# Split fp32r products for the attention scores, a VectorE shuffle for the rotary swap, absolute values on ScalarE, fp32r masks, and another order of ScalarE's work in the first gathered tiles

**Trace summary.** The page is one execution under the profiler, slowest core; times in us unless marked ns, Lnnn a source line. Parts: engine busy times, 40 slices in busy tenths (PEclk is TensorE's granted clock), DMA queues, the critical chain, the costliest instruction groups (busy, mean ns, idle before and its releaser), DMA issues.

```text
span 1927.9 us, 17953 instructions
## 1 busy us (share of the span) xinstructions
PE 1675.3 (87%) x5216; PEld 909.8 (47%) x5216; DVE 1263.9 (66%) x3048; ACT 501.6 (26%) x1268; POOL 876.4 (45%) x718
## 2 busy tenths in 40 slices
PE   7999999899998898887897798789779879887786
PEld 5777777688885443333333333333333323333332
DVE  8655647532338777767776676777667776777766
ACT  3333433301112332222222232222222222222221
POOL 3434437677766454434443433443334344334441
PEclk9999999999999999999999999999999999999999
DMA  5111112223436999999999999999999999999995
GB/s 212 64 46 65 65 55 71 93 77 114 140 119 276 376 423 422 422 423 422 423 423 422 423 423 423 422 423 424 415 416 422 423 419 420 416 421 417 403 418 229
DMA packets 94252, 603.05 MB, mean 313 GB/s; under 512 B 10720, under 2 KB 12000, under 8 KB 27232
## 3 DMA queue, kind: packets, MB, share of 16 engines
q0 software_dynamic: 73728, 536.90, 67.0%
q1 hardware_dynamic: 20448, 65.27, 9.6%
HBM read 600.04 MB, written 2.10 MB: 312 GB/s over the span
## 4 chain that ended last, share of the span: by engine, by line
DMA 44%; PE 37%; DVE 10%; issue 5%; ACT 3%; POOL 1%; SPq 0%; DVEq 0%; POOLq 0%; ACTq 0%
DMA region_a<-in_uv,ids 32%; PE bank L1058 10%; DMA rows_m<-in_uv,ids 6%; PE bank L657 6%; PE bank L658 6%; PE bank L659 6%; DMA rows_x<-in_uv,ids 5%; DVE region_a L1829 2%; PE bank L1029 2%; ACT region_b L1281 1%; PE bank L755 1%; PE bank L713 1%; PE bank L739 1%; POOL region_a L575 1%; PE bank L729 1%
## 5 line engine op out<-in xcount | busy, mean ns | idle before, releaser
L1058 PE MATMUL bank<-region_a,region_b 128*128 128x512 f32 x1360 | 652.4, 619 | 134.1 <-ACT region_b L1281 133.7
L575 POOL DMA_INDIRECT region_a<-in_uv,ids x340 | 357.3, 1051 | 504.2 <-PE bank L1058 428.6
L1829 DVE CUSTOM_DVE_ANT_0 region_a<-region_a,oT 128x1024 f32<-128x1024 f32 x340 | 416.5, 1226 | 233.4 <-DMA region_a<-in_uv,ids 232.8
L1058 PEld LDWEIGHTS bank<-region_a,region_b 128*128 128x128 f32 x1360 | 254.9, 195 | 506.0 <-issue 263.5
L1281 ACT ACTIVATE region_b<-const,act_w 128x128 f32<-128x128 f32 x510 | 176.8, 394 | 819.1 <-DVE act_w L1764 819.1
L1058 PE MATMUL bank<-rows_x,region_b 128*128 128x512 f32 x344 | 173.9, 642 | 48.6 <-ACT region_b L1281 48.6
L1058 PE MATMUL bank<-rows_m,region_b 128*128 128x512 f32 x344 | 168.3, 625 | 28.9 <-ACT region_b L1281 28.6
L657 PE MATMUL bank<-xT_hi,w_hi 128*128 128x512 f32 x416 | 171.8, 413 | 8.6 <-DVE xT_lo L1374 6.0
L520 POOL TENSOR_SCALAR w_hi<-region_a 128x1024 fp32r<-128x1024 f32 x63 | 68.2, 1082 | 225.1 <-PE bank L659 181.5
L659 PE MATMUL bank<-xT_hi,w_lo 128*128 128x512 f32 x416 | 165.0, 397 | 0.0
L658 PE MATMUL bank<-xT_lo,w_hi 128*128 128x512 f32 x416 | 164.7, 396 | 0.0
(11 more groups left out here) (243 smaller groups left out, 2089.5 us busy)
## 6 DMA issues: line engine op xcount, KB each, us to landing
region_a<-in_w_mix SPq DMA_DIRECT2D x35, 512.0 KB, 3.3
region_a<-in_w_gate SPq DMA_DIRECT2D x24, 512.0 KB, 5.9
region_b<-in_w_query SPq DMA_DIRECT2D x8, 1024.0 KB, 9.0
region_a<-in_w_out SPq DMA_DIRECT2D x15, 512.0 KB, 3.6
region_b<-in_w_br SPq DMA_DIRECT2D x24, 256.0 KB, 2.7
region_a<-in_uv,ids POOLq DMA_INDIRECT x340, 18.1
region_b<-in_xT SPq DMA_DIRECT2D x8, 256.0 KB, 5.0
region_a<-in_x SPq DMA_DIRECT2D x2, 1024.0 KB, 7.0
```

What stands on the lines that cost most here:

```text
L575: pool.indirect_dma_start(row_slot(n), None, uv_d, bass.IndirectOffsetOnAxis(ap=ids[:, t, e:e + 1], axis=0)).then_inc(row_loaded[n % RING] ...
L1058: mm = pe.matmul(VSUM[t % 2][c][:, :], diag[:, n % RING, :], row_slot(n)[:, D + c * 512:D + (c + 1) * 512], start=(e == 0), stop=(e == TOP ...
L1829: ins = dve.tensor_tensor_reduce(row_slot(n)[:, 0:D], row_slot(n)[:, 0:D], x1[:, t, :], 1.0, 0.0, ALU.mult, ALU.add, hid[:, t, e:e + 1])
```

**Timings so far.**

- time, median of 3 (lowest to highest): 1928.83 us (1927.72 to 1933.83)
- the profiled execution's own time, and its span: 1929.91 us, 1927.9 us
- mean granted TensorE clock: 0.969 of full speed
- PE busy over the span: 1675.3 us, 87%
- DVE, ACT, POOL busy: 1263.9, 501.6, 876.4 us
- the four mixer rounds: about 31 to 352 us of the span
- the same stretch: PE, DVE, ACT busy of 321 us: 309.4, 193.4, 118.6 us
- the gather, 700 to 1800 us: DMA engines busy throughout, 421 GB/s

**Computes.**

```python
# stick-breaking attention, 8 heads of 64
z = einsum('bhqd,bhkd->bhqk', q_blk, k) * scale
log_one_minus = where(causal, log_sigmoid(-z), 0.0)
rest = cumsum(log_one_minus, reverse=True) - log_one_minus
a = where(causal, exp(log_sigmoid(z) + rest), 0.0)
# differential attention, 4 heads of two 64-wide maps; the first 16 of each 64 dims are rotated
rot = concatenate([x1 * cos - x2 * sin, x2 * cos + x1 * sin], -1)
s = where(key_pos <= qpos, einsum('bhmqd,bhmkd->bhmqk', q_blk, k) * scale, -inf)
p = softmax(s)
attn = p[:, :, 0] - lam * p[:, :, 1]
# expert layer: 8 heads, 16 experts each, gathered rows of u and v
h = einsum('bcd,bced->bce', xb, u)
out = einsum('bce,bced->bcd', gelu(h) * g, v)
```

**Modification.** The score products of both attentions become three fp32r products of high and low parts. The high parts are rounded by ScalarE, the low parts are left by VectorE. The rotary swap becomes a shuffle of VectorE within 32 partitions. The absolute value ahead of the softplus moves from VectorE to ScalarE. The masks are converted to fp32r once. The units are 12 instead of 14 and stand in another order around the stick blocks; in the first two tiles of the gather ScalarE and TensorE take some small pieces in another order, and one gathered row waits less.

```diff
-UNITS = [SBQ, SBK, SBV, DFQ, "turn_sb", DFK, "swap_q", "swap_k", DFV, MXQ, "turn_df", MXK, MXV, "turn_mx"]
+UNITS = [SBQ, SBK, SBV, DFQ, "turn_sb", DFK, DFV, MXQ, "turn_df", MXK, MXV, "turn_mx"]
...
+PARTNER = [(r + HALF) % ROPE if r < ROPE else r for r in range(32)]
...
-                    if first and e == RING - RING_A:
+                    if first and e == RING - RING_A + 1:
                         pool.wait_ge(mix_done, NT - 1)
...
-                if seg in ("swap_q", "swap_k"):
-                    raw = UNITS.index(DFQ if seg == "swap_q" else DFK)
-                    pe.wait_ge(unit_used, i * NU + raw + 1 + 2)
-                    mm = pe.matmul(out[:, :], swap_perm, df_raw[seg == "swap_k"], start=True, stop=True)
-                    mm.then_inc(unit_done, 1)
-                    return
...
-                pe.matmul(out[:, 0:WIDTH[kb]], sb_kT[r, kb * P:(kb + 1) * P], sb_qT[r, kb * P:T],
-                          start=True, stop=False)
+                q, k = ([m[j][r, :] for m in (sb_hi, sb_lo)] for j in range(2))
+                triple(out[:, 0:WIDTH[kb]], [m[:, kb * P:(kb + 1) * P] for m in k], [m[:, kb * P:T] for m in q],
+                       start=True, stop=False)
                 pe.matmul(out[:, 0:P], masks[:, 0, :], masks[:, 1, :], start=False, stop=True).then_inc(z_ready, 1)
...
-                pe.matmul(SCORE[n % 2][:, 0:w], df_raw[0][r, t * P:w], df_raw[1][r, 0:w], start=True, stop=False)
+                q, k = ([hi_lo[j][r, :] for hi_lo in (df_hi, df_lo)] for j in range(2))
+                if t == 0 and m == 0:
+                    pe.wait_ge(df_split, i * 2 + 2)
+                triple(SCORE[n % 2][:, 0:w], [part_[:, t * P:w] for part_ in q], [part_[:, 0:w] for part_ in k],
+                       start=True, stop=False)
                 pe.matmul(SCORE[n % 2][:, t * P:w], masks[:, 0, :], masks[:, 2, :],
                           start=False, stop=True).then_inc(score_ready, 1)
...
                 project(i, 7)
-                project(i, 8)
                 stick_block(i, 0, 0)
                 stick_block(i, 0, 1)
+                project(i, 8)
                 project(i, 9)
-                project(i, 10)
                 stick_block(i, 0, 2)
                 stick_block(i, 0, 3)
-                project(i, 11)
-                project(i, 12)
+                project(i, 10)
                 stick_block(i, 1, 0)
                 stick_block(i, 1, 1)
-                project(i, 13)
+                project(i, 11)
                 stick_block(i, 1, 2)
                 stick_block(i, 1, 3)
                 stick_sum(i)
...
+            def round_sb(i, j):
+                act.wait_ge(unit_done, i * NU + j + 1)
+                act.activation(sb_hi[j][:, :], PROJ[j][:, :], ACT.Copy, scale=(QSCALE, 1.0)[j]).then_inc(sb_rounded, 1)
+            def round_df(i, j):
+                act.wait_ge(roped, i * 2 + j + 1)
+                act.activation(df_hi[j][:, :], df_raw[j], ACT.Copy).then_inc(df_rounded, 1)
...
-            def softlog(i, a, blocks=()):
-                act.wait_ge(abs_ready, i * 2 + a + 1)
-                act.activation(soft_log[a], soft_log[a], ACT.Exp).then_inc(act_step, steps.add())
-                for kb in blocks:
-                    save_z(i, a + 1, kb)
+            def softlog(i, a):
+                act.wait_ge(z_copied, i * 2 * NT + (a + 1) * NT + 2)
+                act.activation(soft_log[a], sb_aT[a], ACT.Abs).then_inc(act_step, steps.add())
+                act.wait_ge(act_step, steps.value())
+                act.activation(soft_log[a], soft_log[a], ACT.Exp, scale=-1.0).then_inc(act_step, steps.add())
                 act.wait_ge(act_step, steps.value())
                 act.activation(soft_log[a], soft_log[a], ACT.Ln, bias=one).then_inc(softlog_ready, 1)
...
-                softlog(i, 0, (0, 1))
+                softlog(i, 0)
+                save_z(i, 1, 0)
+                save_z(i, 1, 1)
                 save_z(i, 1, 2)
                 save_z(i, 1, 3)
+                round_df(i, 0)
                 softlog(i, 1)
-                for a in range(2):
-                    for kb in range(NT):
-                        stick_weights(i, a, kb)
+                for kb in range(NT):
+                    stick_weights(i, 0, kb)
+                round_df(i, 1)
+                for kb in range(NT):
+                    stick_weights(i, 1, kb)
                 for t in range(NT):
-                    for j in range(3):
-                        softmax_exp(i, t, j)
+                    softmax_exp(i, t, 0)
+                    softmax_exp(i, t, 1)
+                    if ahead and 0 < t < 3:
+                        round_sb(i + 1, t - 1)
+                    softmax_exp(i, t, 2)
...
                 if g == 4 and weighed:
+                    root(3)
                     copy_tile_queries(2)
+                if g == 5 and not weighed:
                     copy_tile_scores(2)
-                if g == 5 and not weighed:
-                    root(3)
                     copy_x1T(3)
-                if g == 7 and not weighed:
+                if g == 7 and weighed:
                     copy_tile_queries(3)
-                if g == 7 and weighed:
+                if g == 8 and weighed:
                     copy_tile_scores(3)
...
+                if seg in (SBQ, SBK):
+                    j = u
+                    dve.wait_ge(sb_rounded, i * 2 + j + 1)
+                    dve.scalar_tensor_tensor(sb_lo[j][:, :], src[:, :], (QSCALE, 1.0)[j], sb_hi[j][:, :].bitcast(F32),
+                                             ALU.mult, ALU.subtract).then_inc(unit_used, 1)
+                elif seg == DFQ:
+                    dve.tensor_scalar(df_raw[0], src[:, :], QSCALE, None, ALU.mult).then_inc(unit_used, 1)
...
-                elif seg in ("swap_q", "swap_k"):
-                    raw = df_raw[seg == "swap_k"]
-                    dve.tensor_tensor(swapped, src[:, :], rope_sin, ALU.mult).then_inc(unit_used, 1)
-                    then(dve.tensor_tensor(raw, raw, rope_cos, ALU.mult))
-                    dve.wait_ge(unit_used, i * NU + u + 1 + 2)
-                    then(dve.tensor_tensor(raw, raw, swapped, ALU.add))
...
+            def evicted(i, seg):
+                dve.wait_ge(unit_used, i * NU + UNITS.index(seg) + 1 + 2)
+            def swap_halves(j):
+                then(dve.stream_shuffle(df_turned[j], df_raw[j], PARTNER))
+                then(dve.tensor_tensor(df_turned[j], df_turned[j], rope_sin, ALU.mult))
+            def add_turned(j):
+                raw = df_raw[j]
+                then(dve.tensor_tensor(raw, raw, rope_cos, ALU.mult))
+                dve.tensor_tensor(raw, raw, df_turned[j], ALU.add).then_inc(roped, 1)
+            def rest_of_df(i, j):
+                dve.wait_ge(df_rounded, i * 2 + j + 1)
+                dve.tensor_tensor(df_lo[j][:, :], df_raw[j], df_hi[j][:, :].bitcast(F32),
+                                  ALU.subtract).then_inc(df_split, 1)
...
+            dve.tensor_copy(masks[:, :, :], masks_raw[:, :, :])
...
-            def take_abs(i, a):
-                dve.wait_ge(z_copied, i * 2 * NT + (a + 1) * NT + 2)
-                dve.scalar_tensor_tensor(soft_log[a], sb_aT[a], -1.0, sb_aT[a], ALU.mult, ALU.min).then_inc(abs_ready, 1)
...
             def stick_part(i):
+                evicted(i, DFQ)
                 unit(i, 5)
-                unit(i, 6)
+                swap_halves(0)
+                add_turned(0)
                 add_softplus(i, 0)
                 round_softplus(0)
                 rest_of_softplus(0)
+                evicted(i, DFK)
+                unit(i, 6)
+                swap_halves(1)
                 unit(i, 7)
-                take_abs(i, 1)
-                unit(i, 8)
+                add_softplus(i, 1)
                 add_z(i, 0, 0)
                 add_z(i, 0, 1)
-                add_softplus(i, 1)
+                unit(i, 8)
+                round_softplus(1)
+                rest_of_softplus(1)
                 unit(i, 9)
-                unit(i, 10)
-                round_softplus(1)
                 add_z(i, 0, 2)
                 add_z(i, 0, 3)
-                rest_of_softplus(1)
-                unit(i, 11)
-                unit(i, 12)
+                add_turned(1)
+                rest_of_df(i, 0)
+                unit(i, 10)
                 add_z(i, 1, 0)
                 add_z(i, 1, 1)
-                unit(i, 13)
+                unit(i, 11)
                 add_z(i, 1, 2)
                 add_z(i, 1, 3)
+                rest_of_df(i, 1)
```

More of the change, by code:

```diff
@@ L69 @@
 LATER_BEGUN = {12: (0, 1), 13: (2, 3), 14: (4, 5), 15: (6, 7)}
+ROPE, HALF = HD // 4, HD // 8
+PARTNER = [(r + HALF) % ROPE if r < ROPE else r for r in range(32)]
 SCORES = 5 * NT
@@ L86 @@
 CAUSAL = sum(WIDTH)
-C_IDENT, C_TRI, C_ONES, C_PERM = 0, P, 2 * P, 3 * P
-C_INV = 4 * P
+C_IDENT, C_TRI, C_ONES = 0, P, 2 * P
+C_INV = 3 * P
 C_SIGN = C_INV + 1
@@ L156, in build_layer @@
         at += 4 * T
```

(54 more changed lines are left out.)

**Estimate beforehand.** The prediction took TensorE to bound the mixer rounds and DMA the gather. From 1928.8 us it took 20 us for the rounds and 2.5 us for the gather's opening, giving about 1906 us, range 1898 to 1917.

**After the run.** Slower: a run takes 0.95% more time than it did.

The changed kernel took 1947.48 us (median of 4, 1946.41 to 1951.54) against 1928.32 us: a ratio of 1.0095, 95% interval 1.0082 to 1.0109. It is 19 us slower, where 22 us faster was forecast.

A forecast was written before the change was run, and what follows sets the result against it.

The forecast's parts named there:

- TensorE bounds the rounds, so what it is spared counts: Mixer rounds: TensorE, busy 84.0 of 85 us, sets the time; sparing it shortens the kernel unless another chain takes over.
- The two swap products: Mixer rounds: the two swap products on TensorE, 1.01 us each, vanish, saving 2.0 us a round.
- Three fp32r products save 0.36 us for each 512 columns, 3.6 us a round: Score blocks: three products at 0.23 us replace one of 1.05 us, 0.36 us less; ten such blocks a round.
- The fp32r masks may save a little: Mask products in the mixer rounds: converting masks to fp32r may save a little; no separate size given.
- 1 to 2 us of waits a round are given back, 4 to 8 us in all: Mixer rounds: the second head's softplus has less TensorE work ahead of it; waits return 4 to 8 us in all.
- VectorE loses about as much as it gains, and has room: VectorE in the mixer rounds: work lost about equals work gained, with room in the sum at 47.9 of 85 us.
- The strongest other way is a longer ScalarE chain, with 7 us or more a round: Rival: absolute value, exponential, logarithm with table loads delay stick blocks 7 us or more a round; near 1935 us; slower 0.02.
- The gather's new order gives 2 to 3 us: Gather's opening, 640 to 660 us: DMA share 0.83, about 3.4 us lost; the new order may recover 2 to 3 us.
- the rounds end 20 us earlier: Four mixer rounds: 24 to 28 us saved less 4 to 8 us of waits, so they end about 20 us earlier.

**Why the prediction was wrong.**

The main cause: in the part of each round where the stick-breaking weights are made, TensorE ran out of work before what it needed next was ready. It waited 16 us in four rounds at two places where it had not waited before, and it was granted half the clock in stretches that cost up to 17 us more of its time than before. The larger wait, 10.6 us, is at the products that sum the softplus (the stick blocks). From the second head's last score block its split softplus took 17.1 us through ScalarE and VectorE (third round), and TensorE's work beside it had shrunk by about 6.5 us, the chain only by 4.4. The smaller wait, 5.4 us, is for one bank copy of 0.41 us, which stood on VectorE behind late steps of the rotation and of the low parts.

The evidence is in what brought the time back, from 1947.5 us. Putting those late steps behind VectorE's last addition, and two score blocks ahead of one projection, gave 1928.4 us with nothing of the new arithmetic removed. The first of these edits alone gave 1939.8 us, the second alone 1945.2. Taking out the split with its roundings and low parts gave 1929.9 us: there the chain was 13.8 us in the third round, and the waits at the stick blocks were 0.9 us.

- *TensorE bounds the rounds, so what it is spared counts.* Right for the kernel before: it was busy 84.0 of 85 us. But there the busy share is an average, and a bound of that kind holds only while nobody is late. The second head's softplus had been ready 0.1 us before TensorE came for it. The two swap products were spared as forecast: 1.01 and 0.52 us, with 0.3 us more in the projection behind the second, about 1.9 us a round against 2.0.
- *Three fp32r products save 0.36 us for each 512 columns, 3.6 us a round.* This step failed. The 0.23 us was read inside a row of like products. In a score block the first product, and the one ahead of the mask, take 0.33 us: 0.89 us instead of 0.69. At 128 columns three products take 0.47 us where the plain one took 0.42. The split saved 1.2 us a round (with bf16 masks), a third of the forecast.
- *The fp32r masks may save a little.* Wrong in sign: a mask product went from 0.16 to 0.25 us from start to start behind a wide block, 1.6 us more a round. With bf16 masks put back alone the kernel took 1939.7 us.
- *1 to 2 us of waits a round are given back, 4 to 8 us in all.* This is the step that turned the sign. That the second head's softplus must be ready with less TensorE work ahead of it was named, and rightly. But the two waits took 4 us a round; over the rounds all waits together grew by 12 us. And the clock behind a wait was left out of the sum, as if it were nothing: up to 17 us. Right behind a wait of 1.79 us the granted clock was 0.50 from 252 to 254 us, the lower of its two levels. The Trainium skill, "TensorE: Matmul & The Clock Gate", section "HAM oscillation — how this bites in real kernels", describes a loop in which a wait for a transfer makes TensorE begin each pass at the low clock. The trace agrees for waits on VectorE, with such a stretch in the first, second, third and fourth round (78, 166, 252 and 338 us). It is not so every time: with VectorE's late steps moved alone, a wait of 1.78 us at 243 us was followed by none, and in the changed kernel the stretch at 128 us follows no wait of over 0.5 us.
- *VectorE loses about as much as it gains, and has room.* It gained more than it lost: 193.4 us of work in four rounds became 213.1 (31 to 374 us), stretched instructions included. There was room in the mean, 60% busy before and 62% after, but the mean was not the question. From 160 to 170 us it was busy 9.93 of 10 us, and the copy stood behind two steps of the rotation and one low part. The softplus chain was lengthened in another way. In all four rounds the second head's addition began 0.3 to 0.4 us behind a subtraction of GpSimd and took 3.3 to 3.4 us, its rounding about 2.9. Without the split the addition began up to 0.07 us ahead of that subtraction or with it, and they took 1.5 and 1.1 to 1.2 us. From the logarithm to the split softplus that is 9.6 against 6.7 us. That this tips the wait is read from the traces of all the runs, which agree; it was not tested by moving GpSimd's work.
- *The strongest other way is a longer ScalarE chain, with 7 us or more a round.* It was in part what came: the chain did hold up the stick blocks, by about 2.6 us a round. But ScalarE's part got shorter. It ended the second head's logarithm 7.4 us behind its last score block, where it had been 13.3 us before, and the absolute value needed no table load. VectorE's part got longer, 9.6 us instead of 8.2.
- *The gather's new order gives 2 to 3 us.* The mechanism was right, the size too small: alone it took 5.8 us off the kernel before, and the DMA share of the weak window went from 0.83 to 1.02.

The forecast had the rounds end 20 us earlier, and they ended 22 us later. Of these 42 us about 17 are the clock, 10 the products, 6 the masks and 4 to 8 the waits.

**What to carry to other kernels.**

Before work is moved to an engine that has room in the mean, look at it in the stretch where the critical engine next waits for it, and at its program order: a copy of 0.41 us on which TensorE depends must not stand behind 6 us that nobody needs yet. Where a chain through other engines runs beside TensorE's work, compare the two lengths: a margin of 0.1 us is none. When TensorE is nearly full, price a wait at its length plus the low clock that may follow it. And look at which of VectorE and GpSimd begins first in such a chain. Price short matmuls of mixed kinds by their starts in just that sequence, with their masks, and not by the pace of a long row.

**What the runs showed of the hardware.**

- VectorE's instructions between SBUF tiles are held up while GpSimd runs a subtraction that began first: 0.83 became 2.86 us, 0.69 became 2.74 us and 1.48 became 3.41 us. The two shorter ones ended 0.55 to 0.7 us behind GpSimd's. The Trainium skill, "SBUF — State Buffer", section "Who interferes with whom", says that a VectorE instruction with two SBUF inputs contends with a GpSimd instruction that reads SBUF, that one in a two-port mode contends with GpSimd too, and that the one issued first blocks the other wholly. The trace agrees: in these three VectorE was the later one and lost about 2 us each time. Where VectorE's addition began 0.07 us ahead, it took 1.49 us and GpSimd's subtraction 3.68 instead of 2.38. The first one is not always untouched, though: with GpSimd's 0.7 us behind, the addition took 1.9 to 2.0 us.
- A mask product of 128 columns in fp32r cost about 0.09 us more than one in bf16 in the same place (0.25 against 0.16 us), and its weight load took 0.186 us instead of 0.096.
- A shuffle within 32 partitions of 128x512 fp32 took 0.75 us on VectorE, little more than a copy from PSUM (0.68 us).
